# Rotary tables from two factors in SBUF, built on GpSimd, in place of table loads

## The chip, the cores and the metric

One Trainium2 chip, all 8 cores. The metric is the device time in microseconds of the slowest core. Cores 2b and 2b+1 share the latent request b (each takes half of its queries and all of its keys); each core also takes two of the 16 context requests. There is no traffic between cores.

## The reference

One layer of a hybrid trunk. A normalised, modulated input goes through one projection that feeds differential attention (8 heads, two softmax maps each) and a bidirectional gated linear recurrence (8 blocks); both are gated and go through one output projection. What the change touches is the rotary embedding of the latent queries and keys, token t at row t // 64 and column t % 64:

```python
def axial_rope(t):
    row = jnp.repeat(jnp.arange(rows), GRID_W)
    col = jnp.tile(jnp.arange(GRID_W), rows)
    inv = ROPE_BASE ** (-jnp.arange(nf) * 2.0 / half)     # nf = 16, half = 32
    def rot(x, pos):
        ang = pos[:, None] * inv[None, :]
        x1, x2 = x[..., :nf], x[..., nf:]
        return concatenate([x1 * cos - x2 * sin, x1 * sin + x2 * cos])
    return concatenate([rot(t[..., :half], row), rot(t[..., half:], col)])
```

A channel thus turns by an angle of the row alone or of the column alone.

## The kernel before

The kernel has three stages: projections and recurrence (to about 1165 us), attention over 8 heads, and the output projection. Only the first is touched. Activations lie transposed in SBUF (hT: 1024 channels, 4096 latent and 512 context tokens, in groups of 512). Work on TensorE goes in one static list (ORDER): the tile preparation and head 0's projections first, then for each recurrence block j the units of BLOCK, with the projection units of the heads 1 to 7 filled in at its dots. Every other engine walks the same list with a delay per kind of unit (merged), and engines meet by semaphores. Each unit takes one of four PSUM banks in turn.

The units of a head that matter here are twelve pairs "k" and "p", in the order K_UNITS: query and key of groups 0 to 3, then the key of groups 4 to 7 alone. For unit m:
- TensorE projects 512 tokens (L1219, "k"), ScalarE copies them to bf16 (L852, qb_ok), TensorE permutes them (L1350, "p").
- VectorE multiplies the projection by the cosine table (L1027, rt1_ok), and the permuted copy by the signed sine table (L1032, rt2_ok). L1027 first waits for rope_ok of unit m-2, whose buffer it takes.
- GpSimd adds both (L758, rope_ok), and SyncE stores the sum (L611).

The tables have three buffers, ctab and stab. SyncE loads table k = 8j + g, 512 columns of cosine and of sine, as soon as the last unit of table k-3 is multiplied (LAST_OF_TABLE: units 1, 3, 5, 7, 8, 9, 10, 11), so 64 tables, 128 loads.

The recurrence of block j runs on the same engines: convolution (L1324) and gates (L1336, L1337) on TensorE, their functions on ScalarE (L894, L910, L917, L925), and on VectorE L1070 (out of PSUM), L1079 and L1086 (two operands in SBUF), the backward scans L1109, the long forward scan L1115 and the gated output L1123. GpSimd adds both directions (L784, four L787 back to back behind L1115). GpSimd also issues the loads of w_ada at the start (L716) and of the weights of each head. L1001 opens the small chain of VectorE that makes the norm of four tiles.

## Time and profile before

| | us |
|---|---|
| median of 2 runs | 2583.52 (2514.02 and 2653.01) |
| the profiled execution | 2513.57 |
| its span on core 5, the slowest | 2512.0 |
| spans of the 8 cores | 2492.5 to 2512.0 |
| TensorE busy | 2166.6 (86%) |
| VectorE busy | 1123.3 (45%) |
| ScalarE busy | 1785.7 (71%) |
| GpSimd busy | 359.9 (14%) |

The busy shares are means over stages with different limits. Queue q1, which takes the loads and stores of SyncE, moved 163.18 MB.

### The profile page before, as it was taken

The page shows a single profiled execution, that of the slowest core. Times are in us where ns is not written, and L with a number is a line of the kernel's source. Part 1 is how long each engine was busy: PE and PEld are TensorE (multiplying, and loading weights), DVE is VectorE, ACT ScalarE, POOL GpSimd, SP SyncE. Part 2 cuts the span into 40 slices and gives each one's busy share as a digit, 9 for nine tenths or more (in the row PEclk, how much of TensorE's full clock was granted, in tenths as well). Part 3 has the DMA queues.
Part 4 walks back from the last instruction along what each step waited for, and adds up shares of the span by engine and source line. Part 5 has one row for each costly group of instructions (what it writes and reads, how often), then busy time and mean ns, then how long its engine had stood idle before and what let it go on. Part 6 is the DMA issues. An engine that isn't in the chain of part 4 may idle for free.

```text
span 2512.0 us, 54477 instructions; the slowest of 8 cores (2492.5 to 2512.0 us)
## 1 busy us (share of the span) xinstructions
PE 2166.6 (86%) x19568; PEld 1323.1 (53%) x19568; DVE 1123.3 (45%) x2412; ACT 1785.7 (71%) x2302; POOL 359.9 (14%) x269
## 2 busy tenths in 40 slices
PE   4768887879787878884999998999999999999697
PEld 4645453526353544553665565656556555666343
DVE  1364757575747577674124243242323334242321
ACT  1244767565656567583998888999999999999311
POOL 1211313131221213121100100000000000000143
PEclk9978998989898999997999999999999999999899
DMA  7565535334242525324602002020200102002186
GB/s 247 122 198 114 126 71 117 70 99 84 75 94 76 106 64 127 74 81 139 167 6 97 22 4 81 6 81 6 80 6 10 77 4 81 6 8 56 54 231 172
DMA packets 179750, 209.69 MB, mean 83 GB/s; under 512 B 77088, under 2 KB 138784, under 8 KB 176416
## 3 DMA queue, kind: packets, MB, share of 16 engines
q1 hardware_dynamic: 128208, 163.18, 21.3%
q0 software_dynamic: 51280, 43.03, 9.3%
q8 instruction: 162, 2.65, 0.4%
q14 instruction: 100, 0.82, 0.1%
HBM read 164.08 MB, written 62.05 MB: 90 GB/s over the span
## 4 chain that ended last, share of the span: by engine, by line
PE 51%; ACT 19%; DVE 14%; issue 10%; DMA 4%; POOL 1%; DVEq 1%; ACTq 0%; SPq 0%; POOLq 0%
PE psum L1399 16%; ACT arena L934 11%; PE psum L1382 10%; PE psum L1219 9%; PE psum L1448 6%; PE psum L1276 5%; PE psum L1324 2%; DVE arena L1086 2%; ACT arena L917 2%; DMA arena<-w_ada 2%; ACT arena L910 1%; ACT arena L925 1%; DVE arena L1115 1%; DVE arena L1109 1%; PE psum L1418 1%
## 5 line engine op out<-in xcount | busy, mean ns | idle before, releaser
L934 ACT ACTIVATE arena<-psum 128x1024 bf16<-128x1024 f32 (+1 forms) x1184 | 1092.1, 1068 | 81.8 <-PE psum L1382 79.3
L1399 PE MATMUL psum<-arena 128*128 128x129 bf16 x9344 | 728.9, 222 | 6.0 <-DVE arena L1134 3.6
L1399 PEld LDWEIGHTS psum<-arena 128*128 128x128 bf16 x9344 | 535.1, 98 | 258.3 <-issue 256.3
L1219 PE MATMUL psum<-arena 128*128 128x512 bf16 (+1 forms) x2048 | 498.0, 394 | 58.8 <-DMA arena<-w_ada 19.6
L1382 PE MATMUL psum<-arena 64*128 64x512 bf16 (+1 forms) x2368 | 463.4, 382 | 51.5 <-ACT arena L934 30.6
L1219 PEld LDWEIGHTS psum<-arena 128*128 128x128 bf16 (+1 forms) x2048 | 234.6, 131 | 292.0 <-issue 119.0
L1134 DVE COPY arena<-psum 128x387 f32<-128x387 f32 (+1 forms) x120 | 54.4, 509 | 577.8 <-PE psum L1399 577.8
L1276 PE MATMUL psum<-arena 128*128 128x128 bf16 x3840 | 247.1, 227 | 22.1 <-DVE arena L1027 6.2
L1276 PEld LDWEIGHTS psum<-arena 128*128 128x128 bf16 x3840 | 238.6, 102 | 47.3 <-issue 29.5
L1382 PEld LDWEIGHTS psum<-arena 64*128 64x128 bf16 x2368 | 136.0, 93 | 207.2 <-issue 96.9
L758 POOL TENSOR_TENSOR arena<-arena 128x512 bf16<-128x512 f32 x96 | 134.8, 1405 | 402.0 <-DVE arena L1032 402.0
L798 POOL TENSOR_TENSOR arena<-arena 128x2560 f32<-128x2560 f32 x8 | 44.9, 5618 | 691.9 <-DMA arena<-g_d 691.8
L1448 PE MATMUL psum<-arena 128*128 128x512 bf16 x640 | 139.8, 382 | 0.0
L941 ACT ACTIVATE arena<-psum 128x1024 bf16<-128x1024 f32 x20 | 20.5, 1024 | 133.1 <-PE psum L1448 133.1
L910 ACT ACTIVATE arena<-psum,arena 128x512 f32<-128x512 f32 x112 | 76.0, 679 | 49.6 <-PE psum L1337 30.0
L1336 PE MATMUL psum<-arena 128*128 128x512 bf16 x112 | 47.6, 425 | 71.4 <-ACT arena L894 46.1
L1448 PEld LDWEIGHTS psum<-arena 128*128 128x128 bf16 x640 | 62.9, 98 | 76.5 <-issue 2.0
L1027 DVE TENSOR_TENSOR arena<-psum,arena 128x512 f32<-128x512 f32 x96 | 65.7, 685 | 83.9 <-ACT arena L852 51.7
L1079 DVE SCALAR_TENSOR_TENSOR arena<-arena 128x512 f32<-128x512 f32 x112 | 99.3, 912 | 8.2 <-ACT arena L911 8.0
L1350 PE MATMUL psum<-arena 128*128 128x512 bf16 x96 | 38.6, 402 | 73.8 <-DVE arena L1027 37.3
L1070 DVE TENSOR_SCALAR arena<-psum,arena 128x512 f32<-128x512 f32 x72 | 53.9, 749 | 101.5 <-ACT arena L894 101.0
L917 ACT ACTIVATE arena<-arena 128x512 f32<-128x512 f32 x112 | 90.8, 810 | 11.8 <-DVE arena L1086 11.8
(126 smaller groups left out, 1993.2 us busy)
## 6 DMA issues: line engine op xcount, KB each, us to landing
arena<-xs SPq DMA_DIRECT2D x48, 512.0 KB, 5.9
arena<-rope_cos SPq DMA_DIRECT2D x64, 256.0 KB, 3.2
arena<-rope_ssin SPq DMA_DIRECT2D x64, 256.0 KB, 4.5
arena<-w_ada POOLq DMA_DIRECT2D x12, 1024.0 KB, 10.9
v_d<-arena SPq DMA_DIRECT2D x80, 130.0 KB, 2.0
arena<-v_d SPq DMA_DIRECT2D x8, 1300.0 KB, 10.7
kT_d<-arena SPq DMA_DIRECT2D x80, 128.0 KB, 3.3
g_d<-arena SPq DMA_DIRECT2D x40, 256.0 KB, 2.5
```

The costliest lines, as they stand in the source:

```text
L758: e.tensor_tensor(kq_st[m % 3], rt1[a % 2], rt2[a % 2], ALU.add).then_inc(rope_ok, 1)
L910: v = T.mark(e.activation(out=A_, in_=bank(rb), func=AF.Tanh, scale=0.5, bias=lcon[:, j, d:d + 1]))
L917: v = T.mark(e.activation(out=M_, in_=A_, func=AF.Exp, scale=lcon[:, j, 8 + d:9 + d], bias=lcon[:, j, 8 + d:9 + d]))
L934: e.activation(out=Et[n % NE][:, :, 0:nq], in_=psum[:, 2 * ss_:2 * ss_ + 2, 0:nq], func=AF.Exp, scale=0.125).then_inc(e_ok, 1)
L1027: e.tensor_tensor(rt1[a % 2], pb, ctab[k % 3], ALU.mult).then_inc(rt1_ok, 1)
L1079: e.scalar_tensor_tensor(I_, I_, 1.0, ubuf[m % 3], ALU.add, ALU.mult).then_inc(in_ok, 1)
L1134: e.tensor_copy(av[:, 3 * b_:3 * b_ + n_in, :].rearrange("p a b -> p (a b)"), bank(4 + b_)[:, 0:n_in * 129]).then_inc(avs_cp, 1)
L1219: ins = e.matmul(out, lhsT=lhsT_of(kc), rhs=rhs_of(kc), start=kc == 0, stop=kc == 7)
L1276: ins = e.matmul(pb[:, t * 128:(t + 1) * 128], lhsT=hT[:, kc, a * 512 + t * 128:a * 512 + (t + 1) * 128], rhs=w[:, kc, c0:c0 + 128], start ...
L1382: ins = e.matmul(bank(2 * ss_ + m)[:, 0:nq], lhsT=k_tile(n)[m * 64:(m + 1) * 64, :], rhs=q_cols(n)[m * 64:(m + 1) * 64, :], start=True, st ...
L1399: ins = e.matmul(region(r), lhsT=Et[n % NE][:, m, qs * 128:(qs + 1) * 128], rhs=v_tile(n), start=opens(n, r), stop=kt == nkt - 1, skip_gro ...
L1448: ins = e.matmul(bank(pb + hc), lhsT=mt[i % 3][:, c, :], rhs=wO[:, c, hc * 512:(hc + 1) * 512], start=c == 0, stop=c == 15)
```

## The change

The host sends one array of 128 x 256 f32 in place of two of 128 x 4096: for each channel a row factor and a column factor of the cosine and of the signed sine, 64 values each, of which the one that doesn't belong to the channel is 1. It stays in SBUF (rfac). A table of 512 tokens is eight rows of 64 columns, the product of 8 row factors, each repeated 64 times, and the 64 column factors, repeated 8 times. GpSimd makes this product for cosine and for sine, right behind the add of the last unit that uses the buffer; the first three tables it makes once the factors have landed, behind its weight loads. L1027 waits for tab_ok in place of the load's semaphore. SyncE loses the 128 loads and gets one ahead of the first tiles. The size of the arena grows by 32 bytes.

```diff
@@ sync_prog
-            def table(k):
-
-                g = k % 8
-                if k >= 3:
-                    ph, pg = divmod(k - 3, 8)
-                    e.wait_ge(rt2_ok, 12 * ph + LAST_OF_TABLE[pg] + 1)
-                e.dma_start(out=ctab[k % 3], in_=rope_cos[:, g * 512:(g + 1) * 512]).then_inc(ld_tab[k % 3], 16)
-                e.dma_start(out=stab[k % 3], in_=rope_ssin[:, g * 512:(g + 1) * 512]).then_inc(ld_tab[k % 3], 16)
-
+            e.dma_start(out=rfac.rearrange("p a b -> p (a b)"), in_=rope_f).then_inc(ld_rfac, 16)
             for ti in range(6):
                 tile_load(ti)
-            for k in range(3):
-                table(k)
...
-                elif part == "table":
-                    g = K_UNITS[a][1]
-                    if a == LAST_OF_TABLE[g] and 8 * j + g + 3 < 64:
-                        table(8 * j + g + 3)
@@ pool_prog
             load_gates(1)
+
+            def table(k):
+
+                g = k % 8
+                if k >= 3:
+                    ph, pg = divmod(k - 3, 8)
+                    e.wait_ge(rt2_ok, 12 * ph + LAST_OF_TABLE[pg] + 1)
+                for i, tab in ((0, ctab[k % 3]), (2, stab[k % 3])):
+                    ins = e.tensor_tensor(tab.rearrange("p (r c) -> p r c", r=8), bcast_last(rfac[:, i, 8 * g:8 * g + 8], 64),
+                                          bcast_mid(rfac[:, i + 1, :], 8), ALU.mult)
+                ins.then_inc(tab_ok, 1)
+
+            e.wait_ge(ld_rfac, 16)
+            for k in range(3):
+                table(k)
@@ pool_prog, part "rope"
                     e.tensor_tensor(kq_st[m % 3], rt1[a % 2], rt2[a % 2], ALU.add).then_inc(rope_ok, 1)
+                    g = K_UNITS[a][1]
+                    if a == LAST_OF_TABLE[g] and 8 * j + g + 3 < 64:
+                        table(8 * j + g + 3)
@@ dve_prog, part "k"
-                    e.wait_ge(ld_tab[k % 3], 32 * (k // 3 + 1))
+                    e.wait_ge(tab_ok, k + 1)
                     e.tensor_tensor(rt1[a % 2], pb, ctab[k % 3], ALU.mult).then_inc(rt1_ok, 1)
```

## Rows read from the trace of the kernel before

**Rows 1.** The head of the page.

```profile
span 2512.0 us, 54477 instructions; the slowest of 8 cores (2492.5 to 2512.0 us)
```

**Rows 2.** Stretches: length, busy us of PE, PEld, DVE, ACT, POOL; clock, DMA, GB/s.

```profile
5.00:40.00 35.00, 13.79 (x64) 13.73 (x64) 7.22 (x32) 10.05 (x18) 1.76 (x2) 1.00 0.97 294
...
215.00:1165.00 950.00, 779.95 (x5835) 443.71 (x5833) 614.48 (x823) 598.85 (x939) 212.13 (x170) 0.92 0.38 89
503.00:559.00 56.00, 39.49 (x141) 14.81 (x141) 44.52 (x62) 36.10 (x57) 19.41 (x14) 0.85 0.36 98
559.00:622.00 63.00, 58.70 (x614) 40.77 (x615) 36.24 (x44) 35.18 (x56) 9.55 (x9) 0.97 0.39 84
```

**Rows 3.** The chain of waits by line, of 503 to 559, then 559 to 622.

```profile
by line: issue 19.2%; DVE arena L1109 11.1%; DVE arena L1079 9.6%; DVE arena L1086 8.4%; DVE arena L1032 8.2%; DVE arena L1027 5.7%; ACT arena L925 5.2%; POOL arena L758 4.6%; PE psum L1324 3.8%; PE psum L1219 3.4%; ACT arena L852 3.2%; ACT
...
by line: PE psum L1276 28.4%; PE psum L1219 22.5%; issue 9.0%; PE psum L1324 8.5%; DVE arena L1115 7.1%; DVE arena L1086 4.0%; ACT arena L917 2.6%; PE psum L1336 2.3%; ACT arena L910 2.1%; PE psum L1337 2.1%; ACT L925 2.0%; PE psum L1319 1.
```

**Rows 4.** VectorE from 215 to 1165: busy us, mean ns, idle before it.

```profile
L1079 DVE SCALAR_TENSOR_TENSOR arena<-arena 128x512 f32<-128x512 f32 x112 | 99.3, 912 | 8.2 <-ACT arena L911 8.0
L1109 DVE TENSOR_TENSOR_SCAN arena<-arena 128x512 f32<-128x512 f32 x64 | 91.4, 1428 | 10.5 <-DVE arena L1086 9.7
L1086 DVE TENSOR_TENSOR arena<-arena 128x512 f32<-128x512 f32 x112 | 85.0, 788 | 15.1 <-ACT arena L925 15.0
L1027 DVE TENSOR_TENSOR arena<-psum,arena 128x512 f32<-128x512 f32 x84 | 57.5, 685 | 79.5 <-ACT arena L852 51.7 <-POOL arena L758 23.6 <-DMA arena<-rope_ssin 3.5
...
L1123 DVE SCALAR_TENSOR_TENSOR arena<-arena 128x512 bf16<-128x512 f32 x39 | 41.2, 1056 | 15.1 <-DMA mix_d<-arena 9.1 <-POOL arena L787 6.0
```

**Rows 5.** The chain of waits in order of time: start, us, what.

```profile
22.56 18.36 DMA arena<-w_ada
```

**Rows 6.** GpSimd over the whole span: busy us, mean ns of one, idle before.

```profile
L798 POOL TENSOR_TENSOR arena<-arena 128x2560 f32<-128x2560 f32 x8 | 44.9, 5618 | 691.9 <-DMA arena<-g_d 691.8
...
L791 POOL COPY arena<-arena 128x2048 f32<-128x2048 f32 x1 | 1.9, 1889 | 5.9 <-DMA mix_d<-arena 5.9
```

**Rows 7.** GpSimd in order of time: start, us, in brackets the idle before.

```profile
108.78 1.26 POOL L758 TENSOR_TENSOR arena<-arena 128x512 bf16<-128x512 f32 x1 [21.91 <-DVE arena L1032]
...
550.94 1.52 POOL L758 TENSOR_TENSOR arena<-arena 128x512 bf16<-128x512 f32 x1 [1.67 <-DVE arena L1032]
...
557.26 1.52 POOL L758 TENSOR_TENSOR arena<-arena 128x512 bf16<-128x512 f32 x1 [1.18 <-DVE arena L1032]
```

**Rows 8.** Single lines: ns of one, minimum/median/maximum, first and last start.

```profile
L1079 DVE SCALAR_TENSOR_TENSOR arena<-arena x112: 676/684/1785, 244.8 to 1132.0; 128x512 f32<-128x512 f32 x112
L1109 DVE TENSOR_TENSOR_SCAN arena<-arena x64: 1282/1284/2100, 275.8 to 1151.3; 128x512 f32<-128x512 f32 x64
L1086 DVE TENSOR_TENSOR arena<-arena x112: 667/683/1761, 275.0 to 1150.4; 128x512 f32<-128x512 f32 x112
L758 POOL TENSOR_TENSOR arena<-arena x96: 1256/1503/1719, 108.8 to 1099.0; 128x512 bf16<-128x512 f32 x96
```

**Rows 9.** VectorE's groups in the burst from 503 to 559.

```profile
L1079 DVE SCALAR_TENSOR_TENSOR arena<-arena 128x512 f32<-128x512 f32 x8 | 8.4, 1087 | 0.0
L1109 DVE TENSOR_TENSOR_SCAN arena<-arena 128x512 f32<-128x512 f32 x4 | 8.2, 2052 | 0.6 <-DVE arena L1086 0.5
...
L1027 DVE TENSOR_TENSOR arena<-psum,arena 128x512 f32<-128x512 f32 x11 | 7.6, 687 | 12.3 <-ACT arena L852 7.0 <-POOL arena L758 4.9 <-DMA arena<-rope_ssin 0.3
L1086 DVE TENSOR_TENSOR arena<-arena 128x512 f32<-128x512 f32 x8 | 7.4, 950 | 0.0
```

**Rows 10.** Four sums back to back on GpSimd, and VectorE beside them.

```profile
703.55 5.39 POOL L787 TENSOR_TENSOR arena<-arena 128x512 f32<-128x512 f32 x4
...
705.06 1.53 DVE L1123 SCALAR_TENSOR_TENSOR arena<-arena 128x512 bf16<-128x512 f32 x1 [1.89 <-POOL arena L787]
```

**Rows 11.** VectorE in the tile stage, in order of time.

```profile
182.00 0.97 DVE L1001 TENSOR_SCALAR arena<-arena 128x4 f32<-128x4 f32 x1
183.08 0.17 DVE L969 TENSOR_SCALAR arena<-arena 128x4 int32<-128x4 int32 x1
```

More of the change, by code:

```diff
@@ L234, in build_program @@
     nv_v = nv.rearrange("(t p) f -> p t f", p=128)
-    ar = Arena(nc, 212544)
+    ar = Arena(nc, 212576)
     psum = nc.alloc_psum_tensor("psum", [128, 8, 512], F32).ap()
@@ L256, in build_program @@
     carry = ar.alloc([4], F32)
+    rfac = ar.alloc([4, 64], F32)
     cs_a = ar.alloc([8, 2], F32)
@@ L435, in build_program @@
         ld_wG = [sem("ld_wG%d" % i) for i in range(2)]
-        ld_tab = [sem("ld_tab%d" % i) for i in range(3)]
+        ld_rfac = sem("ld_rfac")
         ld_ck = sem("ld_ck")
@@ L489, in build_program @@
         rope_ok = sem("rope_ok")
+        tab_ok = sem("tab_ok")
         pq_mm = sem("pq_mm")
@@ L582, in tile_load @@
                 e.dma_start(out=xt[ti % 6], in_=src).then_inc(ld_xt[ti % 6], 16)
[L584 to L591 removed]
+            e.dma_start(out=rfac.rearrange("p a b -> p (a b)"), in_=rope_f).then_inc(ld_rfac, 16)
             for ti in range(6):
                 tile_load(ti)
[L595 to L597 removed]
+            for part, j, a in merged(("load", "n", 0), ("kq", "p", 4), ("t", "t", 3), ("P", "P", 3), ("K", "K", 3),
                                      ("V", "V", 3), ("G", "G", 4), ("L", "L", 3)):
@@ L1463, in _rope_tables @@
 def _rope_tables(rev):
-    s = np.arange(T_S)
-    t = (T_S - 1 - s) if rev else s
-    row = (t // 64).astype(np.float32)
-    col = (t % 64).astype(np.float32)
+    p = np.arange(64, dtype=np.float32)
+    if rev:
+        p = p[::-1]
     inv = (np.float32(10000.0) ** (-np.arange(16, dtype=np.float32) * np.float32(2.0) / np.float32(32))).astype(np.float32)
-    cos = np.zeros((128, T_S), np.float32)
-    ssin = np.zeros((128, T_S), np.float32)
+    f = np.ones((128, 4, 64), np.float32)
     for jj in range(128):
         d = jj % 64
-        pos = row if d < 32 else col
-        ang = (pos * inv[d % 16]).astype(np.float32)
-        cos[jj] = np.cos(ang)
+        by = 0 if d < 32 else 1
+        ang = (p * inv[d % 16]).astype(np.float32)
+        f[jj, by] = np.cos(ang)
         sgn = -1.0 if (d % 32) < 16 else 1.0
-        ssin[jj] = sgn * np.sin(ang)
-    return cos, ssin
+        f[jj, 2 + by] = sgn * np.sin(ang)
+    return f.reshape(128, 256)
 def kernel(x_prompt, x_sample, cache_k, cache_v, state_lru, c, c_ctx, w_ada, b_ada, g_pre, w_in,
```

7 lines of the change are left out of this document (2 added, 5 removed).

## The prediction

> **What bounds the kernel now.** I read the busy shares first, then the stretch in which rotary work is done, split by the grain of one head, then the chain of waits in that stretch, and last the durations of single operations there. The profiled core's span is 2512.0 us [rows 1]; the execution took 2513.57 us, so 1.6 us lie around it. The two runs shown are 2514.02 and 2653.01 us; their median of 2583.52 lies between them and belongs to neither. My sum is made against 2513.57, which agrees with the lower run, and I forecast a time that stands beside it. What the measurement can tell from no change is about 2%, here 50 us.
>
> Rotary work lies between 106 and 1100 us; attention after 1165 us uses neither the tables nor their buffers. Of the 950 us from 215 to 1165 TensorE is busy 82%, VectorE 65%, GpSimd 22%, DMA 38% [rows 2]. By these averages GpSimd has plenty of room. But the stretch isn't uniform. Each head has a burst in which the twelve rotary units of the next head meet the backward scans of this one. In the burst from 503 to 559 us VectorE is busy 44.5 of 56 us, TensorE only 39.5, at a granted clock of 0.85; in the 63 us behind it TensorE is busy 58.7, at 0.97 [rows 2]. The chain of waits says the same: in the burst the five largest VectorE lines hold 43% of it and the rotary add on GpSimd (L758) 4.6%, while behind it the two TensorE lines at the head hold 51% [rows 3]. So the question is what GpSimd does to VectorE inside these bursts, as that is where the tables will be built.
>
> **What goes.** 128 loads of 256 KB, 64 each of cosine and sine. Who waits for them? In the loop L1027 sat idle 3.5 us in all for the sine table, against 51.7 for ScalarE and 23.6 for GpSimd [rows 4]. So the loads themselves are hidden, with two side effects. First, the start: from 5 to 40 us the DMA engines are 97% busy at 294 GB/s [rows 2], and three table pairs, 1.5 MB, go through in it; without them what shares the queues lands up to 1.5 MB / 294 GB/s = 5 us sooner. The third piece of w_ada takes 18.36 us and is on the chain [rows 5]; the modulation and all tiles hang on it. I take -5 (bounds -6 and 0, as the pieces behind it might not follow). Second, with DMA 38% busy the stores land a little sooner; VectorE waits 9.1 us for the landing of mix_d [rows 4], and a few other stores cost as much. I take -3 (0 to -15), the 3.5 us of L1027 included.
>
> **What comes, by itself.** 64 tables of two multiplications, 128 GpSimd operations of 128x512 f32. The nearest row is the rotary add: 128x512, 1503 ns in the median, 1256 at least [rows 8]. The operands are broadcast in a new way, one across the middle, one along the last axis; both forms are in the trace: 128x2560 with a middle broadcast takes 5618 ns (2.2 ns an element), a copy with a last-axis broadcast 1889 ns for 2048 elements (0.9 ns), the plain form 1256/512 = 2.5 ns [rows 6, 8]. So neither broadcast is dear, and I take 1.25 to 1.5 us each, 128 x 1.4 = 180 us in all. The first three tables (8 us) are built behind the weight loads, where GpSimd sits idle 21.91 us before its first add [rows 7]: nothing. The next eight fall in 106 to 215 us, where VectorE prepares the tiles.
>
> **What comes, beside VectorE.** 53 tables, 106 operations, remain for the loop. Here is the step that decides. An operation of VectorE with two operands in SBUF does not run beside one of GpSimd: L1079 takes 676 ns at least, 684 in the median, and up to 1785 [rows 8]; in the burst its mean is 1087, that of the scan L1109 2052 against a median of 1284, that of L1086 950 against a median of 683 [rows 8, 9]. L1027, which reads PSUM and SBUF, stays at 687 [rows 9]. One operation waits for the other's end, so it isn't shared bandwidth. Price it twice. In the burst: 8 x 0.40 + 4 x 0.77 + 8 x 0.27 = 8.5 us for 13 GpSimd operations (12 adds and one sum), 0.65 us each. Over the loop: 112 x 0.23 (L1079), 64 x 0.14 (L1109), 112 x 0.105 (L1086), 39 x 0.37 (L1123, against 0.69 for its kind) [rows 4] = 61 us for 124 GpSimd operations (84 adds, 40 sums), 0.49 us each. The table operations come in pairs right behind an add. A train doesn't shut VectorE out: in four sums back to back (5.39 us) the L1123 between them took 1.53 us, so it waited for one of them, not for all [rows 10]. I take 0.57 us, 106 x 0.57 = 60 us more of VectorE (bounds 52 and 69).
>
> The Trainium skill's page "SBUF — State Buffer", section "Who interferes with whom", has this as an exclusive lock on a port pair: a VectorE instruction with two SBUF inputs contends with a GpSimd one that reads SBUF, and the second to issue blocks fully. The rule speaks against this change and the trace agrees: 684 ns becomes up to 1785.
>
> How much of the 60 us moves the end? In the burst VectorE's five lines are 43% of the chain, and part of the 19% of issue time lies between them [rows 3], so 43 to 60%; behind the burst TensorE has the chain and a delay there can be taken up. I take 0.55: +33 us. Bounds: a share of 0.3 on the lower price, +16; all of the higher price, +69.
>
> **The queue behind the tables.** On GpSimd the next add waits for the pair, 2.5 to 3.0 us. Before two of the last three adds of this burst the engine sat idle 1.67 and 1.18 us [rows 7], and in the last five units every add is followed by a table. So each of these adds is late by about 1 us. L1027 waits for the add of two units before (rope_ok) and already does so 23.6 us in the loop [rows 4], 4.9 in this burst [rows 9]. I take half of the 3 us, 1.5 us a head, seven heads: +10 (0 to +20). The wait on tab_ok itself ends no later than that on rope_ok, since a table is at the latest built right before an add that the same L1027 needs. The stores of q and k on SyncE wait for rope_ok too, and the stores queued behind them come a little later; that is in the bounds. In heads 4 to 7 adds lie next to the four sums (L787) on which L1123 waits [rows 10]; a table pair ahead of them is 3 us, in half of the cases on the path: +3 (0 to +12). Weight loads issued from GpSimd come up to 3 us later; no TensorE wait on them heads the chain, so nothing. In the tile stage the eight pairs mostly meet operations that read PSUM, but twice the add already stands right before the small chain of L1001: that one took 0.97 us with the add beside it [rows 11] where its kind takes 0.17. A table pair there can hold it up twice by 1.25; two places: +4 (0 to +5).
>
> **Sum.** -5 - 3 + 33 + 10 + 3 + 4 = +42 us: 2513.6 + 42 = **2556 us**, 1.7% more. Lower bounds together: -6 - 15 + 16 = -5, 2509 us; upper ones: 69 + 20 + 12 + 5 = +106, 2620 us.
>
> **Rivals.**
> (a) Hidden. VectorE has 20% idle even in the burst [rows 2]; if its delays fall into that idle time and TensorE catches up, a share of 0.1 is left, 6 us, and the small terms add 0 to 9: 2514 to 2529, say 2522 us. Against it: the chain runs through VectorE's own operations in the burst [rows 3]. Chance 0.2.
> (b) Slower. VectorE becomes the bound of the whole burst: every operation of a pair meets one with two SBUF inputs (there are 20 large ones in the burst [rows 9]) and costs what one wait costs in rows, up to 1785 - 684 = 1.1 us; 106 x 1.1 = 117 us, 0.7 of it through, plus the queue's 10: +92, 2606 us. It decides from the point at which cost times share passes 0.4 us per table operation (50 us net of the small terms, over 106). For it: the full block and a TensorE that slows with idleness (0.85 in the burst). Against it: TensorE's reserve behind the burst. Chance 0.3, counted from 2575.
> (c) Faster. The loads were what delayed the stores that VectorE and ScalarE wait for, and the lock costs nothing further: 2513.6 - 6 - 15 = 2493 us, 0.8% less. Against it: a DMA share of 38% [rows 2]. Chance 0.04.
> (d) The operation isn't what it says: a broadcast GpSimd operand that costs twice as much (2.8 us) makes GpSimd itself late in the bursts: pairs of 5.6 us against a pitch of 3 to 4 us for the last five units, +8 us a head, 2610 us. The broadcast rows speak against it. Chance 0.03.
> My forecast (2535 to 2575): 0.43.
>
> The range holds the forecast, most of (a) and of (b): 2509 to 2608; the top bound needs every term at its worst. Chances: the part of the forecast above 2564 (0.08) and (b), (d) make slower 0.41; (a), the rest of the forecast and half of (c) make no change 0.57; faster 0.02.
>
> **What would show it.** L1079, L1086 and L1109 longer in the mean (by 60 us together), L1027 and L1070 not: the lock. A table operation of 1.25 to 1.5 us. VectorE busier by some 60 us between 215 and 1165, and the start of attention later by nearly the whole difference. The third w_ada piece 5 us shorter. More idle time of L1027 on L758. I am wrong if the bursts get longer by under 2 us each, if attention starts earlier, or if GpSimd's new operations take over 2 us.

## The result, and the profile after

The changed kernel takes 2522.4 us in the median of its 22 runs beside 2511.75 us in 21 runs of the kernel before on the same chips. The ratio is 1.0035, 95% interval 1.0027 to 1.0043: 8.8 us more, within the 2% that count as no change. Both medians include disturbed executions, in which one die or both run at a lower granted clock (all over 2550 us); the ratio and every comparison of kernels below leave these out. The forecast was 2556 us, 42 us more. The time lies inside the range, in what the text had as rival (a), whose range it gave as 2514 to 2529 us. The profiled execution took 2521.6 us.

The head of its page, busy times and queue q1; it answers to [rows 1] and to the table of times:

```profile
span 2520.1 us, 54479 instructions; the slowest of 8 cores (2508.0 to 2520.1 us)
...
PE 2166.4 (86%) x19568; PEld 1324.6 (53%) x19568; DVE 1151.0 (46%) x2412; ACT 1785.4 (71%) x2302; POOL 507.6 (20%) x397
...
q1 hardware_dynamic: 109920, 129.75, 16.3%
```

The stretches (length, busy us of PE, PEld, DVE, ACT, POOL; clock, DMA share, GB/s), which answer to [rows 2]:

```profile
5.00:40.00 35.00, 20.74 (x96) 20.63 (x96) 11.85 (x48) 12.39 (x22) 2.65 (x3) 1.00 0.91 278
...
215.00:1165.00 950.00, 770.26 (x5755) 436.42 (x5752) 633.24 (x815) 595.63 (x933) 332.43 (x271) 0.92 0.26 58
503.00:559.00 56.00, 36.43 (x131) 13.53 (x130) 44.63 (x59) 33.86 (x52) 31.41 (x23) 0.85 0.08 26
559.00:622.00 63.00, 57.87 (x573) 39.20 (x572) 39.86 (x42) 36.59 (x60) 16.77 (x17) 0.97 0.38 77
```

GpSimd works 332 us in the loop where it worked 212, the DMA share falls from 0.38 to 0.26, and VectorE gains 18.8 us on this core in this stretch. The stretch cuts off the end of the longer loop, though (815 instructions of VectorE on this core, where it had 823). From 215 us to each core's own start of attention, with the same 822 to 824 instructions on every core, the medians of the eight cores are 613.3 us before and 640.7 after: 27 us more of VectorE, and each core of the one lies above each of the other. In the burst from 503 us the clock is the same 0.85 and VectorE's busy time has hardly moved, since the burst now reaches past 559 us: in the stretch behind it VectorE has 39.9 us of work where it had 36.2.

VectorE's groups from 215 to 1165 us, in the order in which they answer to [rows 4] (L1079, L1109, L1086, L1027 and L1123 are now L1084, L1114, L1091, L1032 and L1128):

```profile
L1084 DVE SCALAR_TENSOR_TENSOR arena<-arena 128x512 f32<-128x512 f32 x112 | 101.5, 933 | 7.6 <-ACT arena L916 7.4
L1114 DVE TENSOR_TENSOR_SCAN arena<-arena 128x512 f32<-128x512 f32 x64 | 94.6, 1478 | 10.5 <-DVE arena L1091 9.7
L1091 DVE TENSOR_TENSOR arena<-arena 128x512 f32<-128x512 f32 x112 | 92.7, 857 | 10.3 <-ACT arena L930 10.3
L1032 DVE TENSOR_TENSOR arena<-psum,arena 128x512 f32<-128x512 f32 x84 | 57.5, 686 | 79.3 <-ACT arena L857 46.8 <-POOL arena L760 27.7 <-POOL arena L746 4.2
...
L1128 DVE SCALAR_TENSOR_TENSOR arena<-arena 128x512 bf16<-128x512 f32 x36 | 42.5, 1183 | 15.6 <-DMA mix_d<-arena 8.0 <-POOL arena L792 7.5
...
L993 DVE TENSOR_SCALAR arena<-arena 128x128 bf16<-128x128 bf16 x35 | 11.1, 398 | 0.0
```

The operations with two operands in SBUF are longer in the mean (912 to 933, 1428 to 1478, 788 to 857, 1056 to 1183 ns); L1032, with one operand in PSUM, is not (685 to 686). The first three gained 2.2 + 3.2 + 7.7 = 13.1 us, L1128 about 5 (127 ns for each of 39), and L993, which no step of the forecast named, 4.8 us: it makes the five diagonal matrices of a block's convolution, in bf16 from SBUF to SBUF. Before, under the name L988, its row read

```profile
L988 DVE TENSOR_SCALAR arena<-arena 128x128 bf16<-128x128 bf16 x35 | 6.3, 254 | 0.0
```

The idle time of L1032 on the add rose from 23.6 to 27.7 us, and 4.2 us came on the table.

GpSimd over the whole span, and the table operation by itself (ns of one: minimum, median, maximum), beside [rows 6, 8]:

```profile
L746 POOL TENSOR_TENSOR arena<-arena 128x512 f32<-128x512 f32 x128 | 151.3, 1205 | 0.0
L760 POOL TENSOR_TENSOR arena<-arena 128x512 bf16<-128x512 f32 x96 | 134.4, 1400 | 299.6 <-DVE arena L1037 299.6
```
```profile
L746 POOL TENSOR_TENSOR arena<-arena x128: 1031/1042/1962, 76.3 to 1100.8; 128x512 f32<-128x512 f32 x128
L760 POOL TENSOR_TENSOR arena<-arena x96: 1254/1286/1722, 98.6 to 1107.8; 128x512 bf16<-128x512 f32 x96
```

A multiplication takes 1.04 us in the median, less than any add. Its mean is 1.205 us, 151 us in all: GpSimd waits for VectorE too, up to 1.96 us for one.

The weight pieces on the chain of waits at the start (start, us, what), which answer to [rows 5]:

```profile
29.33 11.98 DMA arena<-w_ada
48.97 8.25 DMA arena<-w_ada
64.87 7.25 DMA arena<-w_ada
```

In the kernel before the same pieces took

```profile
48.56 12.28 DMA arena<-w_ada
75.32 7.53 DMA arena<-w_ada
```

behind the 18.36 us of [rows 5].

Where do 8.8 us lie? The times at which stages are reached, in us, as the median of the eight cores in each kernel's profiled execution:

```
                    before   after
modulation starts     83.4    77.6
last tile is ready   200.8   199.6
8 forward scans      325.8   328.8
                     444.6   450.4
                     569.1   576.7
                     689.8   697.2
                     811.9   820.8
                     929.5   940.5
                    1037.0  1050.1
                    1143.0  1155.9
attention starts    1168.1  1181.9
attention's last exp 2323.6 2339.7
end                 2498.5  2514.0
```

The start gives 5.8 us, the tile stage takes 4.6 of it back (117.4 us before, 122.0 after), and from there the difference grows from -1.2 to +13.8 us at the start of attention, 4.2 of it up to the first forward scan and then 10.8 in the eight heads behind it, 1.4 each. Attention and output add 1.7 more. In the kernel before the slowest core began attention at 1179.4 us, later than the other seven (1162.8 to 1174.8); after, all eight lie between 1176.8 and 1188.5. So the slowest core, which is the metric, moved less (9 us) than the median (13.8). Repeated runs of both kernels on one chip say the same: the median core's span goes from 2499.6 to 2511.7 us, the slowest one's from 2509.6 to 2517.6. The ratio thus shows less than the change costs a typical core.

In the burst from 503 us the chain of waits by line answers to the first row of [rows 3]:

```profile
by line: issue 20.5%; PE psum L1224 9.3%; DVE arena L1114 7.4%; DVE arena L1091 7.4%; DVE arena L1037 7.1%; POOL arena L760 6.8%; DVE arena L1084 5.8%; POOL arena L746 4.9%; DVE arena L1032 4.9%; DVE arena L1099 3.6%; DVE arena L1098 3.5%; 
```

The add has gone from 4.6 to 6.8% and the table has 4.9%, 2.7 us.

### The profile page after: what moved, and what is told of

Its sections match the earlier page's. It is cut to its first block, busy times and chain, and to the rows that moved or that the text cites. A ratio compares the mean times of both kernels' runs of the same rounds, so it can differ in the third digit from the quotient of the medians.

```text
span 2520.1 us, 54479 instructions; the slowest of 8 cores (2508.0 to 2520.1 us)
## 1 busy us (share of the span) xinstructions
PE 2166.4 (86%) x19568; PEld 1324.6 (53%) x19568; DVE 1151.0 (46%) x2412; ACT 1785.4 (71%) x2302; POOL 507.6 (20%) x397
## 4 chain that ended last, share of the span: by engine, by line
PE 51%; ACT 18%; DVE 14%; issue 10%; DMA 3%; POOL 2%; DVEq 1%; ACTq 0%; SPq 0%; POOLq 0%
PE psum L1404 16%; ACT arena L939 11%; PE psum L1387 10%; PE psum L1224 9%; PE psum L1453 6%; PE psum L1281 5%; DVE arena L1091 2%; PE psum L1329 2%; ACT arena L922 2%; ACT arena L915 1%; PE psum L1423 1%; ACT arena L930 1%; DMA arena<-w_ada 1%; DVE arena L1120 1%; DVE arena L1114 1%
## 5 line engine op out<-in xcount | busy, mean ns | idle before, releaser
L746 POOL TENSOR_TENSOR arena<-arena 128x512 f32<-128x512 f32 x128 | 151.3, 1205 | 0.0
L817 POOL TENSOR_TENSOR arena<-arena 128x1024 f32<-128x1024 f32 x20 | 46.7, 2337 | 328.5 <-DVE arena L1217 328.5
L1084 DVE SCALAR_TENSOR_TENSOR arena<-arena 128x512 f32<-128x512 f32 x112 | 101.5, 933 | 7.6 <-ACT arena L916 7.4
L1032 DVE TENSOR_TENSOR arena<-psum,arena 128x512 f32<-128x512 f32 x96 | 65.8, 686 | 84.1 <-ACT arena L857 47.4
```

Source lines behind the costliest of these rows:

```text
L746: ins = e.tensor_tensor(tab.rearrange("p (r c) -> p r c", r=8), bcast_last(rfac[:, i, 8 * g:8 * g + 8], 64), bcast_mid(rfac[:, i + 1, :], ...
L1032: e.tensor_tensor(rt1[a % 2], pb, ctab[k % 3], ALU.mult).then_inc(rt1_ok, 1)
L1084: e.scalar_tensor_tensor(I_, I_, 1.0, ubuf[m % 3], ALU.add, ALU.mult).then_inc(in_ok, 1)
```

## The experiments

The theory of the forecast had the port between VectorE and GpSimd as the main cost, 0.57 us for each table multiplication. The rival at the outset was that the cost is in the order on GpSimd (adds that come late behind a table), and a third was that the loads had given back more than the start. All ratios are to the kernel before.

**Splitting the change: what the loads gave, what the tables cost.** The first kernel builds only the first three tables and neither loads nor builds the rest:

```diff
-                    if a == LAST_OF_TABLE[g] and 8 * j + g + 3 < 64:
-                        table(8 * j + g + 3)
...
-                    e.wait_ge(tab_ok, k + 1)
+                    e.wait_ge(tab_ok, min(k, 2) + 1)
```

> The changed kernel without the 61 tables behind the first three (VectorE goes on with those three, so queries and keys are turned by wrong angles from the fourth group on); neither loads nor multiplications are left. Port theory (a table multiplication holds up VectorE's operations with two SBUF operands, and half of that reaches the end): what is left is the gain from the missing loads, at the start only, 5 us, ratio to the kernel before 0.998. Queue theory (the adds come late behind the tables): the same time, 0.998. Load theory (the loads had also held up the loop, and the tables cost more than the 9 us seen): 15 us or more below before, 0.994 or less. VectorE's busy time from 215 to 1165 us back at about 613 us by all.

It measured 0.9981 [0.9969, 0.9994], 2507.18 us: the loads gave back 0.19%, 4.8 us, and no more. Its groups of VectorE are those of the kernel before:

```profile
L1082 DVE SCALAR_TENSOR_TENSOR arena<-arena 128x512 f32<-128x512 f32 x112 | 99.4, 913 | 8.7 <-ACT arena L914 8.5
...
L1030 DVE TENSOR_TENSOR arena<-psum,arena 128x512 f32<-128x512 f32 x84 | 57.5, 686 | 77.1 <-ACT arena L855 51.8 <-POOL arena L760 24.5 <-issue 0.5
```

So the tables cost 1.0035 - 0.9981 = 0.54%, 13.6 us.

Two kernels put an operation that only writes in place of each multiplication. The first used two fills of 524 ns, with a wait between them:

```diff
-                    ins = e.tensor_tensor(tab..., bcast_last(rfac...), bcast_mid(rfac...), ALU.mult)
+                    e.wait_ge(self_pool, T.mark(e.memset(tab, 1.0)))
+                    ins = e.memset(tab, 1.0)
```

> The changed kernel with each table multiplication replaced by two memsets of the same tile (tables are constant 1, so nothing is turned rightly): GpSimd is busy in the same places for a similar time, but reads no SBUF. Port theory: VectorE's means fall back to those of before (L1084 912, L1114 1428), the time is that of the kernel without tables plus at most 3 us, 0.998 to 1.000. Queue theory: the adds are still late, so if the two memsets take about 1 us the time stays at 1.003.

It measured 1.0006 [0.998, 1.0033], too wide to split 13.6 us. The second kernel has one fill of 1024 bf16 elements over the same bytes, no wait and more runs, and the changed kernel itself was run again beside it:

```diff
-                    ins = e.tensor_tensor(tab..., bcast_last(rfac...), bcast_mid(rfac...), ALU.mult)
+                    ins = e.memset(tab.bitcast(BF16), 1.0)
```

> The changed kernel with each table multiplication replaced by one memset of the tile written as 1024 bf16 values (no right tables), about 0.9 to 1.0 us with nothing between two of them: GpSimd is as busy as with the tables and reads no SBUF. Port theory: half of VectorE's 27 us of excess go with the reads, 7 to 12 us below the changed kernel, 0.999 to 1.001. Queue theory: the adds are as late as with tables, at most 2 us below it, 1.0025 to 1.0035.

> The changed kernel itself, on the same chip and in the same rounds as the memsets: 1.0035, within 0.001.

The fill measured 1.0007 [0.9993, 1.002], the changed kernel 1.004 [1.0026, 1.0055]. The fill takes nearly as long as the multiplication, and VectorE's rows beside it are these:

```profile
L746 POOL MEMSET arena<- 128x1024 bf16 x128 | 117.6, 955 | 0.0
```
```profile
L1083 DVE SCALAR_TENSOR_TENSOR arena<-arena 128x512 f32<-128x512 f32 x112 | 98.2, 904 | 7.6 <-ACT arena L915 7.4
...
L1090 DVE TENSOR_TENSOR arena<-arena 128x512 f32<-128x512 f32 x112 | 84.0, 779 | 12.0 <-ACT arena L929 12.0
L1031 DVE TENSOR_TENSOR arena<-psum,arena 128x512 f32<-128x512 f32 x84 | 57.6, 686 | 79.6 <-ACT arena L856 43.1 <-POOL arena L759 28.7 <-POOL arena L746 7.1
...
L992 DVE TENSOR_SCALAR arena<-arena 128x128 bf16<-128x128 bf16 x35 | 9.3, 477 | 0.0
```

The two-operand operations are back at 904 and 779 ns, so a fill takes nothing from them, and VectorE's busy time up to the start of attention is 616.0 us, where the changed kernel has 640.8 beside it. L992, the diagonals, stays long, 477 ns where the kernel before has 254. The Trainium skill's page "SBUF — State Buffer", section "Who interferes with whom", says that a two-input VectorE instruction contends with a GpSimd one that reads SBUF and not with one that only writes; the rows agree with it. The same section says that a `tensor_scalar` can run in a 2-port mode, and that VectorE contends with GpSimd in it. That fits the 477 ns of L992, but no row tells in which mode L992 ran.

The three kernels divide the cost. Reads beside VectorE: 1.0040 - 1.0007 = 0.33%, 8 us (the two intervals give it about 5 us either way). The rest, that is adds that come behind a table, the tile stage, and L992: 1.0007 - 0.9981 = 0.26%, 6.5 us (again some 5 either way). The median starts of attention, 1164.9 us without tables, 1169.5 with the fill and 1180.0 with the tables, give 10.5 and 4.6 us for the two. With -4.8 for the loads that makes +10, beside the 8.8 of the ratio of 22 runs.

**Doubling the tables.** Each multiplication made twice, one after the other:

```diff
                 for i, tab in ((0, ctab[k % 3]), (2, stab[k % 3])):
+                    e.wait_ge(self_pool, T.mark(e.tensor_tensor(tab..., bcast_last(rfac...), bcast_mid(rfac...), ALU.mult)))
                     ins = e.tensor_tensor(tab..., bcast_last(rfac...), bcast_mid(rfac...), ALU.mult)
```

> The changed kernel with each table multiplication made twice, one after the other. Port theory: about 27 us more of VectorE again, half of it at the end: 14 us above the changed kernel, 1.009. Queue theory: the adds in the last five units of a head are late by 4 us instead of 2 in the train, and the lateness adds up from unit to unit, so more than twice the cost: 1.015 or more. If tables cost nothing: 1.0035.

1.0259 [1.0243, 1.0275], 65 us, above what either theory expected. The second multiplication, with a wait for its end, costs four times the first (2.2% against 0.54%), so neither is a price per operation. The row that says why:

```profile
L1034 DVE TENSOR_TENSOR arena<-psum,arena 128x512 f32<-128x512 f32 x84 | 57.6, 687 | 119.1 <-POOL arena L762 81.6 <-ACT arena L859 30.8 <-POOL arena L748 6.1
```

VectorE now waits 81.6 us for adds, where it waited 27.7. Four multiplications and an add take 5.5 us by the rows above. The last units of a burst come every 3 us or so (the adds at 550.94 and 557.26 us in [rows 7] are two units apart), and two multiplications and an add, 3.4 us, fill that already.

**Where the loads' gain lies.** One kernel keeps the traffic of the table loads at its old places and builds the tables as well, with copies between buffers in DRAM of the same size:

```diff
+                e.dma_start(out=scr_d[2 * (k % 3)], in_=rope_d[:, g * 512:(g + 1) * 512]).then_inc(ld_dum[k % 3], 16)
+                e.dma_start(out=scr_d[2 * (k % 3) + 1], in_=rope_d[:, T_S + g * 512:T_S + (g + 1) * 512]).then_inc(ld_dum[k % 3], 16)
```

> The changed kernel with tables built on GpSimd, and the 128 loads of 256 KB kept as copies from DRAM to DRAM at their old places on SyncE. If the loads cost only at the start: 5 us above the changed kernel, 1.0055, and the modulation starts as late as before (83 us instead of 78). Load theory: 15 us above it, 1.0095 or more.

Two more leave the kernel before as it is, with all its loads, and only start the first table pair later, behind the fifth or seventh piece of w_ada, and the other two behind the third group's tile loads (the fifth is shown):

```diff
-            for k in range(3):
-                table(k)
...
+                    if a == 1:
+                        e.wait_ge(mod_mm, 5)
+                        table(0)
+                    elif a == 2:
+                        table(1)
+                        table(2)
```

> The kernel before (tables loaded), with the first three pairs of loads moved out of the start: the first after the fifth piece of w_ada has been multiplied, the other two behind the tile loads of the third group. If all that the loads cost is their share of the queues from 5 to 40 us, this has the whole gain of the kernel without tables and none of its cost: 4.8 us less, 0.998, the modulation at 77 to 78 us. If the loads in the loop cost too: 0.999 or 1.000.

> The kernel before with the first pair of table loads after the seventh piece of w_ada has been multiplied (76 to 83 us; the run above it in this series had the fifth, and came out at 0.9991), the other two pairs behind the tile loads of the third group. If the start is all that the loads cost: the modulation at 77.4 us as without loads and the full 4.8 us, 0.998. If the loads in the loop cost as well: 0.999.

With the traffic kept and the tables built the ratio is 1.0069 [1.0054, 1.0085], 0.34% above the changed kernel; that is somewhat more than the loads gave, but it is all at the start: the modulation starts 7.9 us later than in the changed kernel, the first forward scan 7.0 and the last 8.3. The kernel before with its first loads moved measured 0.9991 [0.998, 1.0002] and 0.9978 [0.9963, 0.9994], the second from four executions. The pieces of w_ada on the chain, first of the kernel with the traffic kept, then of the last one:

```profile
23.93 15.19 DMA arena<-w_ada
53.60 10.68 DMA arena<-w_ada
71.93 7.04 DMA arena<-w_ada
```
```profile
29.66 11.10 DMA arena<-w_ada
48.40 8.05 DMA arena<-w_ada
64.10 7.55 DMA arena<-w_ada
```

The modulation starts at 85.5 us in the one and 76.8 in the other, against 83.4 before and 77.6 after. And in the loop the last one has all of the old traffic and VectorE as before:

```profile
215.00:1165.00 950.00, 768.33 (x5739) 436.43 (x5737) 612.09 (x822) 595.63 (x933) 217.00 (x173) 0.91 0.36 89
```

Its attention starts at 1164.6 us in the median, that of the kernel without tables and loads at 1164.9. So the gain from the loads is 1.5 MB at the start, and the other 61 tables' loads cost nothing that these runs can tell. The last of these kernels is the fastest that carries out the whole computation: 0.22% below the kernel before (5.5 us, interval 1.5 to 9.3) and 0.57% below the changed one.

**Other places for the tables.** In the changed kernel the last five units of a burst each have an add with a table pair behind it. If the late adds are what costs, moving tables out of there helps; if the meeting with VectorE costs, moving them to quieter units helps as well. The first kernel builds the tables behind the last three adds later, two behind the next head's load of q and k weights and one behind that of v and g:

```diff
-                    if a == LAST_OF_TABLE[g] and 8 * j + g + 3 < 64:
+                    if a == LAST_OF_TABLE[g] and g < 5:
...
+                    table(8 * j + 8)
+                    table(8 * j + 9)
...
+                    table(8 * j + 10)
```

> The changed kernel with the three tables behind the last three adds of a head (their buffers serve the next head) built later: two behind the load of the next head's query and key weights, one behind that of its value weights, in the stretch that TensorE bounds. 45 multiplications remain behind adds. Port theory: what counts is how often a multiplication meets a VectorE operation with two SBUF operands in a stretch that VectorE bounds; three of eight tables leave the bursts, so 5 us of the 13.6 us that the tables cost go: 2515 us, ratio 1.0015. Queue theory: lateness of the adds is made mainly in the last five units, of which two keep a table behind them; the 5 us that the memsets cost go nearly all: also about 1.0015 for its own part, so 1.000 if both hold. If neither place nor train matters: 1.0035 as before.

The second also parts the pairs: one multiplication behind each of units 1 to 7 and 9, two behind unit 8, with cosine and sine awaited apart:

```diff
+            HALVES = {1: [(3, 0)], 2: [(3, 1)], 3: [(4, 0)], 4: [(4, 1)], 5: [(5, 0)], 6: [(5, 1)], 7: [(6, 0)],
+                      8: [(6, 1), (7, 0)], 9: [(7, 1)]}
...
+                    for kk, i in HALVES.get(a, []):
+                        half(8 * j + kk, i)
```

> The late three tables as in the kernel above, and of the other five each multiplication behind an add of its own (one behind each of units 1 to 7 and 9, two behind unit 8; VectorE waits for cosine and sine apart). Queue theory: no add is late any longer, 1.000. Port theory: the same number of multiplications meet the same VectorE operations, so no gain over the kernel above beyond 1 us.

Both were expected below the changed kernel and came out above it: 1.0074 [1.0055, 1.0093], from two executions, and 1.0071 [1.0055, 1.0087], from four. What VectorE does beside the first of them was not in the forecast either. The longest of its lines, then VectorE and GpSimd in order of time:

```profile
L1087 DVE SCALAR_TENSOR_TENSOR arena<-arena x112: 674/684/5320, 238.6 to 1145.8; 128x512 f32<-128x512 f32 x112
```
```profile
865.07 5.32 DVE L1087 SCALAR_TENSOR_TENSOR arena<-arena 128x512 f32<-128x512 f32 x1
```
```profile
864.84 0.94 POOL L706 DMA_DIRECT2D arena<-w_att  x1 [4.42 <-PE psum L1284]
865.80 4.04 POOL L746 TENSOR_TENSOR arena<-arena 128x512 f32<-128x512 f32 x4
```

One operation of 0.68 us took 5.32: it stood from before the first of four multiplications to the end of the last. A train of them does shut VectorE out. It started 0.73 us ahead of the first multiplication, beside GpSimd's DMA issue L706, and without a hindrance would have been through by then; what held it in that time isn't shown. In the changed kernel it happens too, with pairs; GpSimd, then VectorE, from 559 us on:

```profile
559.72 1.29 POOL L760 TENSOR_TENSOR arena<-arena 128x512 bf16<-128x512 f32 x1
560.96 2.04 POOL L746 TENSOR_TENSOR arena<-arena 128x512 f32<-128x512 f32 x2
562.96 1.25 POOL L760 TENSOR_TENSOR arena<-arena 128x512 bf16<-128x512 f32 x1
564.18 2.03 POOL L746 TENSOR_TENSOR arena<-arena 128x512 f32<-128x512 f32 x2
```
```profile
560.98 6.38 DVE L1091 TENSOR_TENSOR arena<-arena 128x512 f32<-128x512 f32 x2
567.54 1.28 DVE L1114 TENSOR_TENSOR_SCAN arena<-arena 128x512 f32<-128x512 f32 x1 [0.17 <-DVE arena L1091]
```

Two operations of 0.68 us take 6.38 us together: pair, add and pair follow each other without a gap. Counted over the loop of the profiled cores, VectorE's two-operand operations waited longer than 1.35 us no time before, twice after (5.1 and 3.7 us), and 11 times with the late tables, 34 us together.

That gave a new theory: the trains are the cost, and gaps between the operations would win. Three kernels let GpSimd wait for the end of each multiplication before it issues the next instruction: the changed kernel, the one with late tables, and the spread one:

```diff
-                    ins = e.tensor_tensor(tab..., bcast_last(rfac...), bcast_mid(rfac...), ALU.mult)
-                ins.then_inc(tab_ok, 1)
+                    op = e.tensor_tensor(tab..., bcast_last(rfac...), bcast_mid(rfac...), ALU.mult)
+                    if i == 0:
+                        e.wait_ge(self_pool, T.mark(op))
+                op.then_inc(tab_ok, 1)
+                e.wait_ge(tab_ok, k + 1)
```

> The changed kernel with the same wait of GpSimd for the end of each table multiplication, places unchanged. Train theory: only few long blocks were seen there (three of 4.4 to 5.8 us on the profiled core), so 5 to 8 us of VectorE's excess go and 3 to 5 us of time: 1.0015 to 1.0025; against it stands 0.1 us for each wait in the queue ahead of the adds. Count theory: 1.0035 or slightly more.

> The kernel with three tables built late, which came out at 1.0074 (four multiplications back to back there held single VectorE operations for 4 to 5 us), with one thing added: GpSimd waits for the end of each table multiplication before it starts its next operation. Train theory (GpSimd operations that follow each other without a bubble keep VectorE out until the last has ended): a VectorE operation now waits for one multiplication only, no two-operand operation of VectorE over 2.1 us besides the scans, VectorE's excess on multiplications falls from 46 to about 25 us, the time to 1.001 to 1.003. Count theory (each meeting costs the same, the late place merely has more of them): 1.0074 stays.

> One multiplication behind each of two adds, three tables late, and the wait of GpSimd behind each multiplication. Its twin without the wait came out at 1.0071, with 12 long blocks worth 34 us by the late multiplications and only 10 us by the 70 others. Train theory: the 34 us fall to 12, no adds late, so 1.000 to 1.001, within noise of the kernel before. Count theory: 1.007.

They measured 1.0044 [1.003, 1.0058], 1.007 [1.0045, 1.0094] and 1.0056 [1.0041, 1.0071]. The wait does open the trains: with late tables the longest operation of that line falls from 5.32 to 2.33 us, and all waits over 1.35 us together from 34 to 7.5 us (read on core 5, at a granted clock of 0.946):

```profile
L1090 DVE SCALAR_TENSOR_TENSOR arena<-arena x112: 680/685/2335, 234.1 to 1139.9; 128x512 f32<-128x512 f32 x112
```

In the changed kernel it brings VectorE's busy time up to the start of attention, the median of eight cores, from 640.7 to 629.9 us, four tenths of what the tables had put on it. The time did not follow in any of the three. What went the other way is the add; the rows of the gap in the changed kernel, and with late tables:

```profile
L1035 DVE TENSOR_TENSOR arena<-psum,arena 128x512 f32<-128x512 f32 x84 | 57.6, 686 | 85.6 <-ACT arena L860 47.4 <-POOL arena L763 37.4 <-issue 0.3
```
```profile
L1038 DVE TENSOR_TENSOR arena<-psum,arena 128x512 f32<-128x512 f32 x84 | 57.6, 686 | 87.2 <-ACT arena L863 43.6 <-POOL arena L763 39.4 <-POOL arena L746 3.7
```

The idle time on the add goes from 27.7 to 37.4 us in the one and from 27.6 to 39.4 in the other: the waits make the queue longer, and what VectorE saves at the port it spends at the add. With the spread kernel, whose adds are not late (26.2 us), the gap may have helped a little, 1.0071 to 1.0056; the intervals overlap.

One kernel, run once, asked whether the broadcast operands make the train so tight. In the late-table kernel it takes plain operands, one tensor twice, in place of the two factors:

```diff
+                    if k >= 8:
+                        h32 = hT[:, i // 2, 0:1024].bitcast(F32)
+                        ins = e.tensor_tensor(tab, h32, h32, ALU.subtract)
+                        continue
```

> The kernel with three tables built late, without waits between the multiplications, but from the ninth table on each operation reads two plain 512-element operands and subtracts them (tables are zero from there, so queries and keys are zero and the attention computes means; its time says little, the loop is what is looked at). If it is the broadcast operands, 1.03 us an operation, that let a train close up: plain operations of 1.26 us let VectorE in between two of them, as the four sums of the recurrence do, and no VectorE operation waits over 1.3 us. If any train closes up: waits of 4 to 6 us as with the broadcast operands.

```profile
L1091 DVE SCALAR_TENSOR_TENSOR arena<-arena x112: 675/685/5083, 239.9 to 1147.6; 128x512 f32<-128x512 f32 x112
```

2529.4 us, and an operation of VectorE takes up to 5.08 us as before: the broadcast is not the reason. But the plain operation was not the one of 1.26 us that the expectation had in mind; it took 1.04 us in the median and 1.155 in the mean, like the multiplication:

```profile
L748 POOL TENSOR_TENSOR arena<-arena 128x512 f32<-128x512 f32 x112 | 126.8, 1155 | 0.3
```

So whether an operation of 1.26 us would have let VectorE in was not tried.

**The table ahead of the add.** The direct test of a late add: the pair stands in front of it, so that every add with a table is late by 2.1 us.

```diff
-                    e.tensor_tensor(kq_st[m % 3], rt1[a % 2], rt2[a % 2], ALU.add).then_inc(rope_ok, 1)
                     g = K_UNITS[a][1]
                     if a == LAST_OF_TABLE[g] and 8 * j + g + 3 < 64:
                         table(8 * j + g + 3)
+                    e.tensor_tensor(kq_st[m % 3], rt1[a % 2], rt2[a % 2], ALU.add).then_inc(rope_ok, 1)
```

> The changed kernel with each table pair ahead of the add of its unit in place of behind it. The add has so far been the operation that starts right behind the sine multiplication of VectorE; now the first table multiplication does. If the place decides the price: VectorE's longer operations now meet table multiplications more often (over 0.3 us for each in place of 0.2 to 0.25) and adds less often. Queue theory: the adds of eight of twelve units are late by 2 us, and L1032 waits for them: idle time on the add from 28 to over 50 us, and 10 to 20 us above the changed kernel, 1.008 to 1.011.

1.0157 [1.0138, 1.0177], from two executions, 31 us above the changed kernel. Its rows:

```profile
L1032 DVE TENSOR_TENSOR arena<-psum,arena 128x512 f32<-128x512 f32 x84 | 57.5, 686 | 115.3 <-POOL arena L763 76.8 <-ACT arena L857 38.1 <-issue 0.3
...
L1084 DVE SCALAR_TENSOR_TENSOR arena<-arena 128x512 f32<-128x512 f32 x111 | 96.3, 894 | 6.0 <-ACT arena L916 5.8
```

L1084 is shorter than in the changed kernel (894 against 933 ns) and the kernel is slower by 31 us; idle time on the add rose by 49 us. So time lost by a late add reaches the end to 31/49 = 0.6 at least. Doubling the tables puts it higher: 56 us above the changed kernel for 54 us more of idle time on the add, of which some 6 are VectorE's longer operations (an estimate, a third of 18.7 us), so 0.9.

## Why the prediction was wrong, by its steps

**What goes: right at the start, nothing behind it.** "-5 (bounds -6 and 0)": the modulation starts 5.8 us sooner, the kernel without tables or loads gains 4.8 us, and moving the first loads alone gains 5.5. "-3 (0 to -15)" for stores that land sooner was not seen: with the whole traffic in the loop, attention starts as early as with none. The 3.5 us of idle time on the sine table went, but the wait for the landing of mix_d only fell from 9.1 to 8.0 us.

**What comes, by itself.** 1.25 to 1.5 us was forecast, by the row of the add; it is 1.04 in the median. Its mean is 1.205, and the whole came to 151 us against the 180 forecast. What makes it shorter than the add is not shown: it isn't the broadcast, as the plain operation on one tensor takes 1.04 us too, nor the output in f32, as the sums L787 write f32 as well and take 1.26. Rival (d) is out.

**What comes, beside VectorE: the step that failed.** "I take 0.57 us, 106 x 0.57 = 60 us more of VectorE (bounds 52 and 69)". Measured is 27 us in all, of which 25 go when the reads go (640.8 against 616.0 us): 0.23 us for each, less than half of the lower bound. The mechanism is right: two-operand lines are longer, L1032 isn't, and a fill in place of the multiplication gives the length back. The price was taken from the wrong neighbour. It divided all of VectorE's excess before, 61 us, by the 124 adds and sums. But an add begins when VectorE's L1037 ends, for that is what releases it, and at that moment VectorE issues its next operation; whether they meet is decided by a common release. A table multiplication begins when the add ends, at a time that nothing on VectorE is tied to. Counted on the profiled cores (VectorE's operations with two operands in SBUF that took over 100 ns longer than the shortest of their line, by the GpSimd operation that was running at their start): of 84 adds 43 met one before and 39 after, of 106 multiplications only 26, which cost 18.9 us. A meeting is no dearer either, 0.73 us for a multiplication and 0.94 for an add before. Before, the eight single sums (L784), released by VectorE as well, met one each time. The 32 of L787 did so 15 times, always as the second or fourth of four; L1123 is released by the end of a sum, which is when the next one starts [rows 10].

The kernel with the table first tests the release. There the first multiplication of a pair has the place right behind L1037's end, and 25 of 53 met an operation, where it was 10 of 53 in the changed kernel; of the second ones 11 did, where it was 16. The adds, now behind the pair, fell from 39 to 27. So the same multiplication meets VectorE about as often as the add once it stands in the add's place: the place behind a common release sets the price.

**"A train doesn't shut VectorE out": wrong.** It does, for 5.1 us in the changed kernel and 4.6 with late tables, beyond the operation's own time. The forecast read one row, the L1123 of 1.53 us among four sums, and made a rule of it. Trains are rare in the changed kernel (two), so this miss has the other sign and cost little, 8.8 of the 27 us. Why VectorE gets in between sums and not between multiplications stays open; the plain operands rule out the broadcast, and the length of the operation (1.04 us against 1.26) is an untested rival. Against that rival stands the add of 1.25 us between two pairs, which didn't let VectorE in either.

**The share: probably too large.** 0.55 was forecast. Reads beside VectorE cost 8 us of time for 25 us of VectorE, a third, with an interval from some 0.1 to 0.55; by the starts of attention it is 10.5 of 25, 0.4. So the runs put it lower but hardly exclude 0.55. In the changed kernel with gaps four tenths of the excess were taken away and the time did not move, but there the adds got later as well. A likely reason, not tested by itself: the forecast took the 43 to 60% that VectorE's lines have of the chain in the burst for the share of its excess that is felt; but the excess falls on operations in the bursts and outside them alike, and where it falls on one that has slack, only the next wait gets shorter. L1091's idle time on ScalarE is an instance: 15.0 us before, 10.3 after [rows 4]. Of 7.7 us more, that took 4.7.

So the port gave +8 where "+33" stood, and this is nearly all of the miss: 25 of 33 us. The price alone, 25 us in place of 60 at the forecast's own share, makes 19 of them; the share makes the other 6.

**The queue behind the tables: half.** "+10", "+3" and "+4" make 17; the fill, which has the same queue and no reads, gives 6.5 (some 5 us either way), with the share of L992 in it. The +4 of the tile stage stands beside 4.6 in the stage times, but 2.0 of these are in the kernel without tables too (119.4 us), so the tables' own part is some 2.6. For the adds the forecast took multiplications of 1.25 to 1.5 us; with 1.04 a pair is 2.1 us, and idle time on the add rose by 4.1 us over the loop and came to 4.2 on the table, against the 10 forecast. L1032's idle time as a whole stayed as it was (79.5 and 79.3 us), as it waited less for ScalarE. The step is right in its sign and its place: doubling the tables or putting them first shows that this is the steep side. A wait on "tab_ok itself ends no later than that on rope_ok" missed by little, 4.2 us in two waits.

**The rivals.** (a), hidden, gave the right time, 2514 to 2529 us, but by luck: its 6 us were 60 us at a share of 0.1, and the runs have 25 at a third. (b) was far off: it needed 0.4 us of time a multiplication, and the reads cost 8 us for 106, 0.08. (c) is out: the loads hid nothing but the start. Of the signs set down ahead, the lock showed at 27 us in place of 60, attention started later by 14 us, right as a place and a third in size, and a head grew by 1.4 us in the mean behind the first scan. "I am wrong if the bursts get longer by under 2 us each" is thus what happened, if a head is taken for its burst.

**What stays open.** Why late tables cost 0.4% more than the same tables behind the adds. Their trains hold VectorE for 34 us, yet opening them left the time at 1.007. The two prices above come near, as an estimate: VectorE's busy time up to attention is 659.8 us there, 19 above the changed kernel, and a third of that is 6 of the 10 us; with the gaps it is 641.5, but 12 us more of idle time on the add, at 0.6, make 7. They don't explain the spread kernel with gaps, where both are as low as in the changed kernel (638.7 and 26.2 us) and the time is 1.0056. And the split of the 6.5 us among adds, tile stage and L992 was not measured.

## What to carry to other kernels

Price contention by position, not by count: ask what releases the new operation and whether the other engine issues at the same moment, and then read the meeting rate of the operation that stands in the same relation. A delay on an engine that is busy two thirds of the time reached the end by a third here (0.1 to 0.55), a delay of the operation that the engine waits for by 0.6 to 0.9; so put the awaited operation first and the table behind it. Before a load is traded for compute, try moving it: here the whole gain was 1.5 MB in the first 80 us, and a later start took it (0.9978) without any compute.

## What the runs showed of the hardware

- GpSimd's f32 product of two broadcast operands, 128x512, takes 1.04 us in the median, and its add to bf16 1.25 at least; the f32 fill of the same size took 0.52, as 1024 bf16 elements 0.955.
- GpSimd operations that read SBUF and follow each other without a gap can keep a two-operand VectorE operation out for the whole train, 3.7 to 5.1 us; with a wait for completion between them it waited 2.0 us at most in the changed kernel. Four sums of 1.26 us in a row let one in behind the second (1.53 us for an operation of 0.69).
- The same table multiplication met a two-operand VectorE operation 25 times in 53 where VectorE's own last operation released it, and 10 times in 53 where a GpSimd add did.
- A fill by GpSimd does not delay two-operand VectorE operations (904 and 779 ns in the mean, as before), but does delay the bf16 `tensor_scalar` from SBUF to SBUF (254 to 477 ns).
- A DMA share of 0.38 in the loop, cut to 0.26, gave no time at all; 1.5 MB less at a share of 0.97 gave 5 us.
